# Finding the experts' tokens: places by max_index instead of counts and one-hot products, six rounds moved into the output projection

## The diff under test

`take_top` is one round: the 8 largest values, their places, and the strike. The softmax of the prompt's tiles and rounds 0 to 5 of its 16 are put into `project_out`, between the sample's tiles 9, 10 and 11, whose loops are unrolled for it; the loads of the embedding's inputs are issued there too. `choose_tokens` runs rounds 6 and 7 on the prompt alone and the last eight on both groups. The places and values found are turned by two transposes and copied into `index` and `gate`; the running count, the one-hot matrices and their products are taken out. The splits of the embedding's operands are cut into parts, and the order of the product's terms is altered. An expert's tokens stand in falling order of affinity, where they stood in rising order of place.

```diff
+def take_top(chain, left, top_v, top_i, rounds, rows):
+
+    FOUND = 3.0
+    dve = chain.eng
+    for r in rounds:
+        chain.step(dve.max(top_v[rows, r], left[rows]))
+        chain.step(dve.max_index(top_i[rows, r], top_v[rows, r], left[rows]))
+        chain.step(dve.match_replace(left[rows], top_v[rows, r], left[rows], -FOUND))
...
+            sp.dma_start(p_raw[:], pT).then_inc(p_in, 16)
+            sp.dma_start(pw_raw[:], w_ple_proj.rearrange("(k p) d -> p k d", p=P)).then_inc(pw_in, 16)
...
+            with act.Fori(0, LOOPED // 2) as it:
                 for s in range(2):
...
+                    tile_work(it, s)
+            tile_work(LOOPED // 2, 0)
+            act.preload_act_table(ACT.Exp)
+            act.wait_ge(soft, 2)
+            act.activation(logits[:, 0:TT1], logits[:, 0:TT1], ACT.Exp).then_inc(exped, 1)
+            act.preload_act_table(ACT.Sqrt)
+            for n in range(LOOPED + 1, TT):
+                tile_work(n // 2, n % 2)
...
+            dve.wait_ge(l_read, 2 + LOOPED)
+            c = Chain(dve, soft)
...
+            normalised(LOOPED // 2, 1, LOOPED + 1)
+            keep_logits(LOOPED % 2, LOOPED, slice(LOOPED, LOOPED + 1))
+            dve.wait_ge(aff_turned, 1)
+            dve.wait_ge(left_set, 3)
+            rank.step(dve.tensor_copy(left[0:NE], ps_t[0:NE].rearrange("p k t -> p (k t)")))
+            take_top(rank, left, top_v, top_i, range(0, 2), slice(0, NE))
+            for n in range(LOOPED + 2, TT):
+                normalised(n // 2, n % 2, n)
+                keep_logits((n - 1) % 2, n - 1, slice(n - 1, n))
+                take_top(rank, left, top_v, top_i, range(2 * (n - LOOPED - 1), 2 * (n - LOOPED)), slice(0, NE))
+            keep_logits((TT - 1) % 2, TT - 1, slice(TT - 1, TT))
...
+            for n in range(LOOPED, TT):
+                if n == LOOPED + 2:
+                    pe.wait_ge(soft, 5)
+                    for k in range(TT1):
+                        last = pe.transpose(ps_t[0:NE, k], logits[:, k], idn[:])
+                    last.then_inc(aff_turned, 1)
+                tile_work((n - 2) // 2, n % 2, aff_in_turns=n == LOOPED + 2)
...
-            for r in range(C1 // 8):
-                rows = slice(0, BOTH if r < C2 // 8 else NE)
-                c.step(dve.max(top8[rows, r % 2], left[rows]))
-                c.step(dve.match_replace(left[rows], top8[rows, r % 2], left[rows], -FOUND))
-            c.step(dve.tensor_scalar(struck[:], left[:], -0.5 * (1.0 + FOUND), None, ALU.is_lt))
-            c.step(dve.tensor_tensor_scan(count[:], struck[:], zeros[:], 0.0, ALU.add, ALU.add))
...
-            with dve.Fori(0, NE // 2) as it:
-                for s in range(2):
-                    one_hot(s, 2 * it + s)
...
+            take_top(c, left, top_v, top_i, range(BEFORE, BEFORE + 1), slice(0, NE))
             dve.wait_ge(exped, 1)
...
+            take_top(c, left, top_v, top_i, range(BEFORE + 1, SHARED), slice(0, NE))
             dve.wait_ge(turned, 1)
...
+            c.step(dve.tensor_copy(left[SIDE:BOTH, 0:T2], ps_a[SIDE:BOTH, :]))
+            take_top(c, left, top_v, top_i, range(SHARED, ROUNDS), slice(0, BOTH))
...
+            c.step(dve.tensor_copy(place[:], flat(top_i)))
...
+            for g, at in ((0, 0), (1, SIDE)):
+                dve.tensor_copy(index[:, 0:NE, g], ps_p[:, 0, at:at + NE])
+                dve.tensor_copy(gate[:, 0:NE, g], ps_p[:, 1, at:at + NE])
...
-                terms = [(v, w, k) for v, w in ((p_hi, w_hi), (p_lo, w_hi), (p_hi, w_lo)) for k in range(KP)]
+                terms = [(v, w, k) for v, w in ((p_hi, w_hi), (p_hi, w_lo), (p_lo, w_hi)) for k in range(KP)]
...
-            with pe.Fori(0, NE // 2) as it:
...
+            pe.transpose(ps_p[:, 0, 0:BOTH], place[:], idn[0:BOTH, 0:BOTH])
+            pe.transpose(ps_p[:, 1, 0:BOTH], top_v[:].rearrange("p r e -> p (r e)"), idn[0:BOTH, 0:BOTH]).then_inc(place_turned, 1)
```

More of the change, by code:

```diff
@@ L1672, in _, with project_out @@
                 last.then_inc(full, 1)
-def project_out(nc, m_hi_d, m_lo_d, x, w_out, w_raw, m_slots, w_hi, w_lo, g_ffn, w_router, ident, logits, h_d, u2_d, m_stored):
+def take_top(chain, left, top_v, top_i, rounds, rows):
[5 more added lines that the diff above has]
+        chain.step(dve.match_replace(left[rows], top_v[rows, r], left[rows], -FOUND))
+def project_out(nc, m_hi_d, m_lo_d, x, w_out, w_raw, m_slots, w_hi, w_lo, g_ffn, w_router, ident, logits, h_d, u2_d, m_stored, left, top_v, top_i, pT, w_ple_proj, p_raw, pw_raw, p_in, pw_in):
     HB = D // BLK
+    LOOPED = TT1
     with ExitStack() as ctx:
@@ L1688, in project_out @@
         ssq, var, root, rstd, fix = (sb(n, [P, 2]) for n in ("ssq", "var", "root", "rstd", "fix"))
+        most, total = sb("most", [P, TT1]), sb("total", [P, TT1])
         ps_h = ctx.enter_context(nc.psum_tensor("ou_ps_h", [P, 2, D], F32))
@@ L1696, in project_out @@
         turned, uT_done, l_full, l_read = sem("turned"), sem("uT_done"), sem("l_full"), sem("l_read")
+        soft, exped, aff_turned, ranked, left_set = sem("soft"), sem("exped"), sem("aff_turned"), sem("ranked"), sem("left_set")
         block = open_block(nc, ctx)
@@ L1742, in _, with tile_work @@
             act.wait_ge(set_up, 1)
-            with act.Fori(0, TT // 2) as it:
-                for s in range(2):
[L1745 to L1751, removed]
+            def tile_work(it, s):
+                act.wait_ge(h_ready, 2 * it + (s + 3))
+                act.activation(squares[:], h[:, s], ACT.Square, accum_out=ssq[:, s:s + 1]).then_inc(rooted, 1)
+                act.wait_ge(rooted, 4 * it + (2 * s + 1))
+                act.activation(root[:, s:s + 1], ssq[:, s:s + 1], ACT.Sqrt, bias=eps[:, 0:1], scale=1.0 / D).then_inc(rooted, 1)
+                act.wait_ge(turned, 2 * it + (s + 1))
+                act.wait_ge(l_full, 2 * it + (s + 1))
+                act.activation(uT[:, s], ps_t[:], ACT.Copy).then_inc(uT_done, 1)
+            with act.Fori(0, LOOPED // 2) as it:
+                for s in range(2):
+                    tile_work(it, s)
[6 more added lines that the diff above has]
+                tile_work(n // 2, n % 2)
         @block.vector
@@ L1783, in _ @@
             normalised(0, 0, 0)
-            with dve.Fori(0, TT // 2 - 1) as it:
+            for done in m_stored:
+                dve.wait_ge(done, 32 * KT * NB // 2)
+            dve.memset(left[:], -1.0).then_inc(left_set, 1)
+            dve.memset(top_v[:], 0.0).then_inc(left_set, 1)
+            dve.memset(top_i[:], 0).then_inc(left_set, 1)
+            with dve.Fori(0, LOOPED // 2) as it:
                 for t in range(2):
@@ L1788, in _ @@
                     keep_logits(1 - s, 2 * it + t, bass.ds(2 * it + t, 1))
-            normalised(TT // 2 - 1, 1, TT - 1)
-            for n in (TT - 2, TT - 1):
-                keep_logits(n % 2, n, slice(n, n + 1))
+            dve.wait_ge(l_read, 2 + LOOPED)
+            c = Chain(dve, soft)
+            aff = logits[:, 0:TT1]
+            over = lambda x: x[:].unsqueeze(2).to_broadcast([P, TT1, NE])
+            c.step(dve.tensor_reduce(most[:], aff, X, ALU.max))
+            c.step(dve.tensor_tensor(aff, aff, over(most), ALU.subtract))
+            dve.wait_ge(exped, 1)
+            c.step(dve.tensor_reduce(total[:], aff, X, ALU.add))
+            c.step(dve.reciprocal(total[:], total[:]))
+            c.step(dve.tensor_tensor(aff, aff, over(total), ALU.mult))
+            rank = Chain(dve, ranked)
+            normalised(LOOPED // 2, 1, LOOPED + 1)
[9 more added lines that the diff above has]
+            keep_logits((TT - 1) % 2, TT - 1, slice(TT - 1, TT))
         @block.tensor
@@ L1832, in _, with tile_work, choose_tokens @@
             score(0, 0)
-            with pe.Fori(0, TT // 2 - 1) as it:
-                for s in range(2):
[L1835 to L1839, removed]
+            def tile_work(it, s, aff_in_turns=False):
+                n = 2 * it + (s + 2)
+                half(it + 1, s, n, 0).then_inc(mm_full, 1)
+                if aff_in_turns:
+                    pe.wait_ge(ranked, 1)
+                turn(1 - s, 2 * it + (s + 1))
+                half(it + 1, s, n, 1).then_inc(mm_full, 1)
+                score(1 - s, 2 * it + (s + 1))
+            with pe.Fori(0, LOOPED // 2 - 1) as it:
+                for s in range(2):
+                    tile_work(it, s)
+            for n in range(LOOPED, TT):
[5 more added lines that the diff above has]
+                tile_work((n - 2) // 2, n % 2, aff_in_turns=n == LOOPED + 2)
             turn(1, TT - 1)
             score(1, TT - 1)
-def choose_tokens(nc, logits, token_ids, slot_numbers, ident, index, gate, pT, w_ple_proj, ple_d, w_ple_gate, wg_hi, wg_lo0):
-    groups = ((0, TT1, C1), (TT1, TT, C2))
+def choose_tokens(nc, logits, left, top_v, top_i, ident, index, gate, p_raw, w_raw, p_in, wp_in, ple_d, w_ple_gate, wg_hi, wg_lo0):
     SIDE = 32
-    FOUND = 3.0
     BOTH = SIDE + NE
+    ROUNDS, BEFORE = C1 // 8, 2 * (TT - TT1 - 1)
+    SHARED = ROUNDS - C2 // 8
```

(154 more changed lines are left out.)

## The computation

```python
h = h + merged @ w['w_out'][i]
u2 = _rmsnorm(h, w['g_ffn'][i])
...
aff = jax.nn.softmax((tok @ w_router).astype(jnp.float32), axis=-1)
cap = max(1, CAPACITY_FACTOR * T // N_EXPERTS)
gate, idx = lax.top_k(aff.T, cap)
xs = tok[idx]
...
out = jnp.zeros((T, d), dtype=u.dtype).at[idx.reshape(-1)].add(ye.reshape(-1, d))
...
h = h + ple_gate * (p[i] @ w['w_ple_proj'][i])
```

## The kernel as it stood

| what | before |
|---|---|
| median of 3 runs | 2958.56 us |
| lowest and highest run | 2954.61 to 2959.04 us |
| profiled execution, time | 2954.92 us |
| profiled execution, span of the core | 2953.3 us |
| mean granted clock of TensorE in it | 0.959 |
| TensorE matmuls busy | 2715.4 us (92%) |
| VectorE busy | 1553.7 us (53%) |
| ScalarE busy | 1293.7 us (44%) |
| GpSimd busy | 317.0 us (11%) |

### Profiler output for the unedited kernel

How to read it: one execution, slowest core, us unless ns; L and a number is a source line. 1 busy time by engine, 2 the same in 40 slices (tenths; PEclk the granted TensorE clock), 3 DMA queues, 4 the chain that set the end, 5 groups by cost and what they waited for, 6 DMA issues and landing times. The chain is left out here.

```text
span 2953.3 us, 40933 instructions
## 1 busy us (share of the span) xinstructions
PE 2715.4 (92%) x15360; PEld 2325.3 (79%) x15360; DVE 1553.7 (53%) x2043; ACT 1293.7 (44%) x1807; POOL 317.0 (11%) x296
## 2 busy tenths in 40 slices
PE   5999999999998877978999967899999999999798
PEld 4889888778877753757877857899999999999686
DVE  5000000171128778877762255677777777777555
ACT  4111111142228876555541132555555555555445
POOL 1000000010003200220120011010011101111021
PEclk9999999999999988999999976899999999999899
DMA  4422221264332223427875642788788788878532
GB/s 151 103 71 72 101 78 59 85 221 144 123 117 70 70 68 103 143 84 234 261 232 198 199 165 98 235 245 250 240 242 262 241 247 247 250 239 241 179 142 81
DMA packets 412602, 486.59 MB, mean 165 GB/s; under 512 B 17737, under 2 KB 359769, under 8 KB 411497
## 3 DMA queue, kind: packets, MB, share of 16 engines
q1 hardware_dynamic: 387168, 383.88, 41.5%
q0 software_dynamic: 25328, 101.30, 10.9%
HBM read 378.76 MB, written 106.36 MB: 164 GB/s over the span
## 5 line engine op out<-in xcount | busy, mean ns | idle before, releaser
L2160 DVE TENSOR_TENSOR ex_w_lo<-ex_w_raw,ex_w_hi 128x2048 fp32r<-128x2048 f32 x195 | 443.9, 2291 | 142.9 <-ACT ex_w_hi L2117 142.9
L2249 PE MATMUL ex_ps_u<-ex_x,ex_w_hi 128*128 128x384 f32 x2048 | 411.8, 342 | 5.1 <-DVE ex_w_lo L2160 5.1
L2117 ACT ACTIVATE ex_w_hi<-ex_w_raw 128x2048 fp32r<-128x2048 f32 x195 | 370.4, 1908 | 0.8
L2249 PEld LDWEIGHTS ex_ps_u<-ex_x,ex_w_hi 128*128 128x128 f32 x2048 | 349.2, 189 | 6.1 <-issue 5.5
L2249 PEld LDWEIGHTS ex_ps_u<-ex_x,ex_w_lo 128*128 128x128 f32 x2048 | 266.4, 192 | 0.6
L2249 PE MATMUL ex_ps_u<-ex_x,ex_w_lo 128*128 128x192 f32 x2048 | 266.2, 273 | 0.0
L2268 PE MATMUL ex_ps_d<-ex_w_hi,ex_h 128*128 128x512 f32 x768 | 265.8, 400 | 0.0
L358 DVE TENSOR_TENSOR w_lo<-w_raw,w_hi 128x2048 fp32r<-128x2048 f32 x14 | 32.1, 2293 | 404.3 <-ACT w_hi L324 404.3
L330 ACT ACTIVATE stage<-ps 128x512 f32<-128x512 f32 (+1 forms) x102 | 55.9, 548 | 402.5 <-PE ps L382 347.1
L2268 PE MATMUL ex_ps_d<-ex_w_lo,ex_h 128*128 128x512 f32 x512 | 202.9, 396 | 0.0
L2134 ACT ACTIVATE ex_beside<-ex_ps_u 128x384 f32<-128x384 f32 x128 | 63.0, 492 | 249.9 <-PE ex_ps_u L2249 249.9
(11 more groups left out here) (393 smaller groups left out, 4894.8 us busy)
## 6 DMA issues: line engine op xcount, KB each, us to landing
ex_w_raw<-in_w_exp_gate SPq DMA_DIRECT2D x64, 1024.0 KB, 8.3
ex_w_raw<-in_w_exp_up SPq DMA_DIRECT2D x64, 1024.0 KB, 7.1
ex_w_raw<-in_w_exp_down SPq DMA_DIRECT2D x64, 1024.0 KB, 6.0
w_raw<-in_w_in SPq DMA_DIRECT2D x15, 1024.0 KB, 5.5
g_d<-gst SPq DMA_DIRECT2D x48, 256.0 KB, 2.0
mg_w_raw<-in_w_ssm_up SPq DMA_DIRECT2D x24, 512.0 KB, 5.8
mg_g_raw<-g_d SPq DMA_DIRECT2D x24, 512.0 KB, 7.2
gw_raw<-in_w_gate SPq DMA_DIRECT2D x16, 512.0 KB, 6.1
```

Source lines behind the costliest of these rows:

```text
L2117: act.activation(unit(w_hi, j), w_raw[:, j % RAW], ACT.Copy).then_inc(w_hi_done, 1)
L2160: dve.tensor_tensor(unit(w_lo, j), w_raw[:, j % RAW], unit(w_hi, j).bitcast(F32), ALU.subtract).then_inc(w_split, 1)
L2249: last = pe.matmul(ps_u[:, j % 2, m, 0:wide * C], w[:, s // 2, k, s % 2, cols], x[:, k, 0:wide].rearrange("p a c -> p (a c)"), start=i == ...
```

## Measured

The edit saved 1.8% of the run time.

| what | before | after |
|---|---|---|
| median | 2957.63 us (4 runs) | 2904.17 us (4 runs) |
| lowest and highest run | 2954.61 to 2959.04 us | 2901.77 to 2904.57 us |
| profiled execution, time | 2954.92 us | 2904.54 us |
| its span | 2953.3 us | 2902.9 us |
| its mean granted clock of TensorE | 0.959 | 0.970 |

The ratio is 0.9816, with a 95% interval of 0.9804 to 0.9828: 53.5 us by the medians, 50.4 us by the two profiled spans. The two figures differ because the profiled execution of before lies low among its four and that of after high among its.

What follows compares the result with a forecast made beforehand. TensorE's product and VectorE's rounds were both to end near 48 us and the last store at 51, saving 53 us of the choosing stage; less projection delays, net about 50 us, so 2908 us, range 2895 to 2928.

Steps and rivals of the forecast that it cites:

- The one-hot half of the stage: Choosing stage, second half: the 38 us of one-hot products go entirely, replaced by some 2 us of transposes and copies.
- another 1.25 us a round: Choosing stage, VectorE: max_index reads the same 1024 elements, adding 1.25 us and making a round 3.75 us.
- 24 steps of 1.36 us: Embedding product on TensorE: 24 half tiles of 1.36 us, 33 us, running freely from about 10 us after the opening.
- 4 us for the halved clock: Embedding product on TensorE: about 4 us added for the halved clock, so done 47 us after the opening.
- The reason given for the shorter product: Embedding product: inputs already loaded and w_hi products first, so it runs freely from about 10 us instead of 25.
- the sum: The forecast's addition for the choosing stage and projection: 53 us saved in the stage, net about 50 us.
- VectorE was to need 45 us: Choosing stage, VectorE: ten rounds of 3.75 us, 37 us, and 45 us with softmax and copies.
- the last store: End of the choosing stage: both chains end near 48 us and the last store makes it 51.
- The rounds were to fit: Output projection: six rounds, two per tile at 7.5 us, fit beside 5 us of normalising in 13.6 us tiles, barely.
- the last logits 1 us late: End of the output projection: the last logits wait 1 us for the rounds moved there.
- The early loads were to hold a tile up: Output projection: the early 2.5 MB of loads may hold a tile up by 1 to 2 us.
- The order of value: Experts: 16 gathers and scatters each holding TensorE up 4 us more would give back 64, about 2972 us; slower 0.03.

## Afterwards

### Why the prediction was right

It forecast 2908 us (2895 to 2928) and faster; 2904.17 was measured. The main cause is the one it named: the 38 us of one-hot products that stood behind the embedding product are off the path, and what stood before them was shortened too. The choosing stage went from 104.24 to 49.95 us, where the prediction had 51. The search by itself, with everything else as before, took the kernel to 2924.27 us; with the counts and one-hot products kept and everything else changed it took 2937.40 us.

Point by point:

- The one-hot half of the stage was to go entirely, for some 2 us of transposes and copies in its place: it goes from 38 us to 0.8, from the turning of the places to the last copy, 1.6 us with the four small instructions before it. With the counts and products kept, they took the same 38 us behind an embedding product that ended 20 us earlier.
- `max_index` was to cost another 1.25 us a round: 1.21 us, plus a load of 0.08. That the search takes a second pass of its own after the values are found is also how the Trainium skill has it, in Vector Engine (DVE) Microarchitecture Reference, section 3.9: recovering the positions is "the separate `MATCH_VALUE_LOAD` + `FIND_INDEX_8` pass"; the trace agrees, with 0.08 and 1.21 us.
- TensorE was to run freely from about 10 us after the opening and be done at 47, in 24 steps of 1.36 us and 4 us for the halved clock: the first half tile was copied out at 11.4, the last at 46.8. The 4 us are in part luck. While the granted clock was 0.50, the lower of its two levels, the first two steps took 2.9 us more than the steps later at 1.00, with four transposes among them, and another 1.2 went to ScalarE's split of the gate weights.
- The reason given for the shorter product, early loads and the order of its terms, is not all of it. TensorE's chain got 18.4 us shorter. With the loads alone put back into the stage, 7.5 of them were lost, and the kernel took 2912.60 us. Some 6 more lie where the split of the gate weights, one instruction of 7.03 us before, is cut into four; the sum had no such hold, and did not say why it would be gone. What is left falls to the wait for the one-hot products' constants, which is gone (with the search alone the product ended 3.0 us sooner for it, or for what goes with it), to the cut splits of the product's own operands and to the order of the terms. No run took the cuts back alone, so this part is read from the traces and not tested.
- VectorE was to need 45 us, both chains were to end near 48, and the last store was to make it 51: the indices were written at 48.4, and the store ends the stage at 49.95. Of VectorE's 48.4 us, 3.0 are a wait for TensorE to turn the sample's affinities, which the sum did not have. That VectorE is at the edge is shown by the run with the six rounds put back into the choosing stage: 2924.05 us, with TensorE idle 22.55 us for VectorE.
- The rounds were to fit beside the projection's normalising, barely, with the last logits 1 us late: the last two tiles' sums on VectorE waited only 0.35 and 0.82 us for TensorE where they had waited more than 8, and TensorE shows no gap. From the last sum to the last logits it took 13.0 us instead of 12.0.
- The early loads were to hold a tile up by 1 to 2 us: the projection came out 3.9 us longer, not 2 to 3 in all. One of them is the last logits. The first tile's sum came 1.4 us later after the first matmul and the second another 0.8 after the first. With the loads put back the projection was 2.1 us shorter, which fits; but with the six rounds put back, which loads just as early, the first sum came when it did before (17.95 us against 18.04), so the loads are not shown to be the cause. The last 0.8 us lie where TensorE turns the affinities of the prompt, which takes it 1.03 us.

What the sum left out: the experts' first tokens landed 13.24 us after the opening instead of 11.61, and the rest of the kernel was 1.9 us shorter. The two nearly cancel, which is luck. The order of value was the way in which it could have come out slower, by 4 us in each of 16 gathers and scatters; it costs nothing of that size: from the experts' first turning to the end it took 1105.1 us with values falling and 1107.0 with places rising. Nor is the later landing due to that order: with the search alone, which has it too, it was 11.72 us. It was 13.21 with the six rounds put back and 11.65 with the loads put back; what makes it 11.6 or 13.2 stays open.

### What to carry to other kernels

When a search and a matrix product run side by side, a result that can be had as a number (a place) should not be turned into a one-hot matrix and multiplied back: here the round grew from 2.56 to 3.9 us, and 38 us behind the rounds went. A longer step on one engine pays in full only if that engine has room: look for it in the stage before, where another engine is the busy one, as here VectorE with 6 of 25 us beside TensorE with 25. Look also at what else the work that goes was waiting for: the one-hot products' constants had held VectorE up for 5.55 us at the opening of the stage. And when work is moved between stages, ask what each chain waits for at the opening of the next: an exponential of 0.24 us behind a split that waits for a load cost VectorE 8.6 us.

### What the runs showed of the hardware

VectorE was held by GpSimd where nothing in the program makes it wait. The timeline of the changed kernel after the opening:

```profile
1737.87 4.51 POOL L1955 TENSOR_TENSOR ch_w_lo<-pw_raw,ch_w_hi 128x2048 fp32r<-128x2048 f32 x1 [10.36 <-ACT ch_w_hi L1969]
...
1739.72 2.75 DVE L1998 TENSOR_TENSOR ch_pair<-logits,ch_total 128x64 f32<-128x64 f32 x1
1742.36 7.00 POOL L1958 TENSOR_TENSOR ch_p_lo<-p_raw,ch_p_hi 128x1024 fp32r<-128x1024 f32 x3
```

In the run with the search alone the like instruction, on three times the elements, ran while GpSimd was idle:

```profile
1736.52 0.29 DVE L1935 TENSOR_TENSOR logits<-logits,ch_total 128x192 f32<-128x192 f32 x1
```

The multiplication of 64 columns takes 2.75 us, and ends at 1742.47 where GpSimd's subtraction ends at 1742.38. In the run with the one-hot products kept it happened four times in a row behind four subtractions of GpSimd: 2.93 us for the multiplication, 2.14 for a copy of 64 columns, and 2.55 and 2.52 for two casts of 192 that took 0.34 and 0.33 before.

```profile
1739.11 2.93 DVE L2021 TENSOR_TENSOR logits<-logits,ch_total 128x64 f32<-128x64 f32 x1
...
1742.19 2.14 DVE L2023 COPY ch_pair<-logits 128x64 f32<-128x64 f32 x1 [0.15 <-DVE logits L2021]
1744.26 2.55 DVE L2025 CAST ch_value<-ch_ids 128x192 fp32r<-128x192 f32 x1
...
1746.65 2.52 DVE L2026 CAST ch_value<-ch_ids 128x192 fp32r<-128x192 f32 x1
```

The rounds were not held: in the changed kernel MAX8 ran in 1.22 us at 1742.62 and FIND_INDEX8 in 1.21 at 1743.95, with GpSimd's subtractions of 7.00 us in full course. The Trainium skill, in SBUF — State Buffer, section "Who interferes with whom", says that an instruction of VectorE with two inputs from SBUF, or a copy or cast in a two-port mode, shares a port pair with GpSimd, and that the later one is blocked until the other has finished; the trace agrees, with the 2.75 us, the 2.14 of the copy and the 2.55 of the cast, and with the rounds, which have one input each. No run took the hold away, so that it costs the changed kernel anything is not shown; VectorE waits 3.0 us for TensorE shortly after.
